# A weight stream laid out by partition instead of by pair of DMAs

**Profile.** How to read it: one execution, slowest core, us unless ns; L and a number is a source line. 1 busy time by engine, 2 the same in 40 slices (tenths; PEclk the granted TensorE clock), 3 DMA queues, 4 the chain that set the end, 5 groups by cost and what they waited for, 6 DMA issues and landing times.

```text
span 786.9 us, 6042 instructions; the slowest of 8 cores (781.3 to 786.9 us)
## 1 busy us (share of the span) xinstructions
PE 607.2 (77%) x2633; PEld 237.7 (30%) x2633; DVE 126.9 (16%) x291; ACT 88.2 (11%) x156; POOL 3.2 (0%) x9
## 2 busy tenths in 40 slices
PE   3799997767867677677698675868777888776897
PEld 2354442222312222222233131313232333222234
DVE  3008450220040013003531000000001010100011
ACT  2001142110110011011221000000001010000011
POOL 1000000000000000000000000000000000000000
PEclk9999999998899999998879898877777777898787
DMA  9999999999999999999999999999999999999994
GB/s 278 355 344 335 344 355 336 345 343 344 349 341 346 343 348 339 350 342 343 352 338 346 344 341 336 346 346 341 347 346 341 348 346 346 346 346 346 336 339 145
DMA packets 11303, 265.63 MB, mean 338 GB/s; under 512 B 1263, under 2 KB 1263, under 8 KB 2189
## 3 DMA queue, kind: packets, MB, share of 16 engines
q1 hardware_dynamic: 10944, 263.72, 97.4%
q10 hardware_dynamic: 333, 1.53, 0.7%
HBM read 264.72 MB, written 0.52 MB: 337 GB/s over the span
## 4 chain that ended last, share of the span: by engine, by line
DMA 71%; PE 25%; DVE 2%; issue 1%; ACT 1%; SPq 0%; DVEq 0%; ACTq 0%
DMA ring<-weights 71%; PE psum L781 9%; PE psum L759 6%; PE psum L982 5%; PE psum L768 3%; ACT mixers L351 1%; PE psum L900 1%; PE psum L951 0%; DVE ht_region L665 0%; PE psum L1007 0%; PE psum L945 0%; PE psum L816 0%; DVE stats L516 0%; PE psum L775 0%; DVE x L669 0%
## 5 line engine op out<-in xcount | busy, mean ns | idle before, releaser
L781 PE MATMUL psum<-ring,cmap_region 128*64 128x512 f32 x704 | 198.5, 725 | 56.8 <-DMA ring<-weights 56.8
L781 PE MATMUL psum<-ring,ht_region 128*64 128x512 f32 x576 | 152.3, 646 | 46.4 <-DMA ring<-weights 46.4
L982 PE MATMUL psum<-ring,mixers 128*64 128x256 f32 x704 | 96.4, 439 | 24.9 <-ACT mixers L351 20.0
L781 PEld LDWEIGHTS psum<-ring,cmap_region 128*64 128x64 f32 x704 | 57.7, 163 | 190.3 <-issue 114.6
L781 PEld LDWEIGHTS psum<-ring,ht_region 128*64 128x64 f32 x576 | 46.7, 146 | 138.9 <-issue 79.2
L351 ACT ACTIVATE mixers<-psum 64x512 f32<-64x512 f32 (+3 forms) x65 | 34.0, 526 | 411.5 <-PE psum L781 332.8
L982 PEld LDWEIGHTS psum<-ring,mixers 128*64 128x64 f32 x704 | 56.7, 157 | 61.2 <-ACT mixers L351 21.4
L759 PE MATMUL psum<-ring,ht_region 128*128 128x512 f32 (+1 forms) x160 | 66.4, 576 | 5.2 <-DMA ring<-weights 4.4
L711 DVE TENSOR_TENSOR mixers<-psum,mixers 64x512 f32<-64x512 f32 x11 | 7.5, 683 | 237.5 <-ACT mixers L351 237.5
L636 DVE TENSOR_TENSOR g_sum<-psum,g_tmp 64x512 f32<-64x512 f32 x16 | 10.9, 683 | 207.6 <-ACT g_tmp L351 207.6
L759 PEld LDWEIGHTS psum<-ring,ht_region 128*128 128x128 f32 x160 | 31.4, 198 | 39.4 <-issue 32.2
(11 more groups left out here) (118 smaller groups left out, 179.0 us busy)
## 6 DMA issues: line engine op xcount, KB each, us to landing
ring<-weights SPq DMA_DIRECT2D x58, 4096.0 KB, 38.5
ring<-weights SPq DMA_DIRECT2D x6, 2048.0 KB, 18.3
ring<-weights SPq DMA_DIRECT2D x5, 1024.0 KB, 12.2
x<-x_window SPq DMA_DIRECT2D x1, 1024.0 KB, 7.8
cmap_region<-pool_map ACTq DMA_DIRECT2D x1, 1024.0 KB, 17.2
ring<-weights SPq DMA_DIRECT2D x4, 256.0 KB, 9.6
out<-h_tok SPq DMA_DIRECT2D x2, 256.0 KB, 2.1
vecs<-vectors ACTq DMA_DIRECT2D x1, 410.0 KB, 8.0
```

Source lines behind the costliest of these rows:

```text
L781: last_mm = mm(psum[half, bank, :], lhs[:, k, OWN], slot[:, i * NW:i * NW + NW], start=k == 1 or (k == 0 and bias_row is None), stop=k >= ...
L982: last_mm = mm(psum[half, c, 0:HW], f_t[:, j % 2, i, :], slot[:, at:at + HW], start=j == 0 and i == 0, stop=j == FC - 1 and i == SLOT_KT - 1)
```

**Old kernel.**

| | us |
|---|---|
| median of 2 runs (lowest, highest) | 788.28 (786.54, 790.02) |
| the profiled execution's own time | 788.67 |
| its span, first to last instruction, slowest core (6) | 786.9 |
| spans of all cores | 781.3 to 786.9 |
| TensorE matmuls busy, core 6 | 607.2 (77%) |
| VectorE, ScalarE busy, core 6 | 126.9, 88.2 |

**Computes.**

```python
h = rms_norm(x, norm_mix_pre[l])
z = h @ w_in[l]
...
y_a = gmlp_mixer(za, ...) @ a_w_out[l]
y_b = sliding_window_attention(q, k, v, b_sinks[l]) @ b_w_out[l]
y_c = multiscale_pool(zc, c_w_map[l], c_scale[l])
y_d = conformer_conv(zd, ...) @ d_w_out[l]
merged = jax.nn.sigmoid(h @ w_gate[l, 0] + b_gate[l, 0]) * y_a
...                                   # the same for y_b, y_c, y_d
x = x + rms_norm(merged @ w_o[l], norm_mix_post[l])
h2 = rms_norm(x, norm_ffn_pre[l])
gu = h2 @ w_ffn_in[l]
f = (jax.nn.silu(gu[..., :D_FF]) * gu[..., D_FF:]) @ w_ffn_out[l]
x = x + rms_norm(f, norm_ffn_post[l])
```

**Patch.** The host now puts the slots of the stream beside each other by partition: partition p has all its 250 rows of 8 KB in one piece of 2,048,000 bytes, followed by 4 KB of zeros that nobody reads. A DMA of n slots reads the same n x 8 KB for each partition as before, in one row, but the rows of two neighbouring partitions begin 2,052,096 bytes apart. The number, the size and the order of the DMAs, their waits and the work of every engine are the same in both sources.

```diff
-TURNS = 2
+PAD = 1024
...
-                if n == GROUP:
-                    turn = (g - len(HEAD)) % TURNS
-                    block = s - turn * GROUP
-                    rows_in = w[block * P:(block + TURNS * n) * P, :].rearrange("(p h q) m -> h p q m", h=TURNS, q=n)[turn]
-                else:
-                    rows_in = w[s * P:(s + n) * P, :].rearrange("(p q) m -> p q m", q=n)
+                rows_in = w[:, s * SLOT:(s + n) * SLOT].rearrange("p (q m) -> p q m", q=n)
...
-    alone = [(s, n) for s, n, _ in fetches(len(stream)) if n != GROUP]
-    blocks = [(s, TURNS * GROUP) for s in range(sum(HEAD), len(stream) - sum(TAIL), TURNS * GROUP)]
-    parts = []
-    for s, n in sorted(alone + blocks):
-        parts.append(np.stack([shared[name][i] for name, i in stream[s:s + n]], axis=1).reshape(n * P, SLOT))
-    shared = {"weights": np.concatenate(parts)}
+    rows = np.stack([shared[name][i] for name, i in stream], axis=1).reshape(P, -1)
+    shared = {"weights": np.pad(rows, ((0, 0), (0, PAD)))}
```

**Estimate beforehand.** The prediction took the weight stream to bound the kernel: 758 us for its bytes at 346 GB/s, a few us before the first bytes and 26 us behind the last gave 787 us, range 768 to 811 us.

**Effect.** About level: a run takes 0.32% more time than it did.

The kernel after took 791.11 us (median of 43 runs, 788.5 to 792.66), the kernel before, run beside it, 787.91 us (42 runs). The ratio is 1.0032, with a 95% interval of 1.0022 to 1.0042: slower by 0.32%, which is 0.0032 x 787.91 = 2.5 us. The medians lie further apart, 3.2 us; the means of all runs, 790.92 and 788.37 us, differ by 2.55 us, as three runs of before at 793.5 to 796.3 us raise its mean. The profiled execution took 791.19 us; its cores' spans are 784.9 to 788.7 us, 787.1 on average, where those of before were 781.3 to 786.9 us, 784.5 on average.

The account below looks back on a forecast made before the run.

Parts of the forecast that it names:

- The step that failed: Weight stream: an even 346 GB/s at DMA share 1.00 looks like the engines' limit; places of 32 KB rows should matter little.
- only the rate can move: Weight stream: bytes, DMAs and waits unchanged; 262.1 MB at 346 GB/s take 758 us.
- The forecast of 787 us: Whole kernel: about the same stream rate, so the span of before; chance 0.58 for within 2%.
- The strongest way to the slower side: Weight stream at 335 GB/s: 782 us for the bytes, end at about 811 us; 0.25 for slower by over 2%.
- No change in the tail: After the last weights land at about 761 us: 26 us of matmuls, the norm and the store, expected unchanged.

**Why the prediction was wrong.**

What bounds the kernel was read rightly. The weight stream does: when only the places of its rows were changed, the kernel took 0.9989 of the time before without the pad (786.4 us), 1.0032 with the change (791.1 us) and 1.963 with rows exactly 2 MB apart (1548.9 us), with the same 6042 instructions on a core throughout.

The main cause of the measured outcome is the spacing that the 4 KB of pad gives to the partitions' pieces, not the 2 MB between them. With the pad the kernel took 1.0032 of the time before (1.0022 to 1.0042). With the pieces equally long but lying against each other, 2,048,000 bytes apart, it took 0.9989 (0.9969 to 1.0009), and with the pad's 512 KB kept but moved behind the last piece 1.0005 (0.9991 to 1.0018). With the pad alone added to the layout before, rows 68 KB apart in place of 64 KB, it took 1.0024 (1.0011 to 1.0037); this third leg is the weakest, as the array there also grew by 14.5 MB and the bytes were low on two cores only. With the change a core's weight queue moved 239.23 MB from 20 to 720 us on average where it had moved 240.72 MB; without the pad it moved 241.02 MB.

- **The step that failed: "So even a rate looks more like the carrying engines' own limit than like conflicts between addresses, and rows of 32 KB are long enough that where the next one begins should matter little".** It was read from a DMA share (mean busy share of the 16 DMA engines) of 1.00 and some 346 GB/s in every stretch. With rows exactly 2 MB apart the same engines, with DMAs and rows of the same lengths, moved 174 to 181 GB/s in two stretches of 100 us, with a share of 0.98 to 1.01 and nearly as evenly (164 to 186 GB/s in the slices between start and end). So a full share and an even rate don't tell whether the engines or the places they read from set the limit, and where the next row begins matters: by 0.4% for 4 KB more, by half the rate at exactly 2 MB. Whether the 346 GB/s of the layout before are the engines' own limit stays open.
- **The change removes no byte, no DMA and no wait, and only the rate can move.** This held: packets and megabytes of the profile are the same to the last digit, and the rate fell by 0.62% in the profiled executions.
- **The forecast of 787 us, about the rate of before.** It came from the failed step. The movement was up by 0.32%, small beside 2% but clear of what the runs scatter. That 787 lies near 791.1 is luck of this spacing: the same reasoning gives 787 us for rows exactly 2 MB apart, which took 1548.9 us.
- **The strongest way to the slower side: rows 2 MB apart meet worse than rows 64 KB apart, 335 GB/s and 811 us.** The direction was right, and that the places decide it. The reason was not, since 2,048,000 bytes of distance cost nothing, and the size was taken from the poorest 20 us of a page: on core 0 the rate from 20 to 720 us fell from 346 to 343 GB/s.
- **No change in the tail.** The work behind the last weights is the same, and on core 0 it took as long, 26.1 us before and 25.8 after. On core 4 it took 27.0 us before (from the landing at 759.1 us) and 24.5 us after (from 762.2 us), at a granted clock of 0.74 and 0.89 from 760 to 787 us, so the tail hid part of the later landing there.

TensorE's clock is not the cause: without the pad the dies ran at 0.815 and 0.802 with spans of 782.4 and 781.3 us, with it at 0.817 and 0.850 with 788.0 and 786.2 us. The higher clock goes with the longer spans.

What holds the rate of the layout before at 345 to 346 GB/s no run here settles. The layouts without loss agree (240.72 MB from 20 to 720 us before, 241.02 without the pad), as they would under a common ceiling. The Trainium skill, "HBM Reference", section "Specifications (TRN2)", gives about 358 GB/s as a core's share of a memory that two cores read. The trace agrees as far as it goes: every core stands at 345 to 346 GB/s from 20 to 720 us, just below that; no run here had one core streaming alone.

With rows exactly 2 MB apart the cores moved 173 to 178 GB/s from 20 to 720 us, for 345 to 346 before. The Trainium skill, "DMA: Bandwidth & Descriptors", section "Latency and other measured facts", tells of a loss of this kind for HBM to HBM copies, 207 GB/s at a row pitch of 512 KiB, 164 at 2 MiB and 103 at 4 MiB, with 214 at the last pitch once it is padded by 4 KiB, and advises to pad such a pitch by a few KiB. The trace agrees on 2 MiB in kind, with a larger loss, and a pitch of 2 MB + 64 KB brought nearly all of it back (1.0028 for 1.963 of the time before). The advice is for large powers of two: where the pitch was 2,048,000 bytes, 125 x 16 KB, nothing had to be mended, and the 4 KB cost 0.4% (1.0032 for 0.9989 of the time before).

What stays open is why 4 KB more between pieces costs a few tenths of a per cent. The spacings tried put the ratios at 1.0086 for 32 KB, 1.0024 for 68 KB, 1.0028 for 2 MB + 64 KB, 1.0032 for 2,052,096 bytes, 0.9989 for 2,048,000 bytes and 1 for the 64 KB of before. At 64 and 68 KB two 4 MB DMAs read a block of 8 MB in turn, at the others they don't. No rule that these runs show orders them; neither the distance nor what the spacing leaves over multiples of 2 MB (its low 21 bits) does alone, and rows that begin at odd multiples of 4 KB aren't needed for the loss, since 2 MB + 64 KB has it too.

**What to carry to other kernels.**

When a stream of DMAs is the bound, the spacing of its rows is a parameter of its own, to be measured: a full DMA share and an even GB/s don't say that it is harmless. A spacing of exactly 2 MB nearly doubled the kernel's time here; avoid it. Before padding a spacing that is no power of two, time it without the pad. To see a change of some tenths of a per cent in a profile, compare the bytes of one queue over a long stretch on all cores, not the GB/s of slices.

**What was not expected of the hardware.**

- Rows exactly 2,097,152 bytes apart: 173 to 178 GB/s per core from 20 to 720 us in place of 345 to 346, the kernel at 1.963 of its time, and a 4 MB DMA landing 81.9 to 86.6 us after its issue (medians of the eight cores) where it took 36.7 to 38.5 us before.
- The closest rows were not the fastest: 4 MB in one piece, 32 KB apart, took 795.2 us, while rows 2,048,000 bytes apart took 786.4 us.
- The DMA engines read as busy (0.98 to 1.01) at half the rate.
- With rows 68 KB apart, cores 0 and 1 of the profiled execution moved 239.65 and 239.70 MB from 20 to 720 us, and all others 240.4 to 240.8 MB: in one execution the cost in bytes fell on two neighbouring cores. Over 12 runs the spans of all eight were longer than before, by 3.0 us on these two and 1.2 to 2.3 us on the others.
